# The last input unit of each FFN 2 block: split into high and low parts, with the low part on GpSimd

**Profiler page.** How to read it: one execution, slowest core, us unless ns; L and a number is a source line. 1 busy time by engine, 2 the same in 40 slices (tenths; PEclk the granted TensorE clock), 3 DMA queues, 4 the chain that set the end, 5 groups by cost and what they waited for, 6 DMA issues and landing times.

```text
span 707.4 us, 7916 instructions; the slowest of 8 cores (702.8 to 707.4 us)
## 1 busy us (share of the span) xinstructions
PE 695.7 (98%) x2967; PEld 515.5 (73%) x2967; DVE 388.8 (55%) x614; ACT 249.2 (35%) x321; POOL 225.6 (32%) x99
## 2 busy tenths in 40 slices
PE   9999999999999999999999889999999999999996
PEld 5878888888888888888887756777777655566664
DVE  5558564645555461111212755776654576888896
ACT  5622222222222222221223143533322344655575
POOL 0235444444534434344344445453442000000000
PEclk9899999999999999999999999999999999999999
DMA  8632322323222232322222463444656299999994
GB/s 238 218 119 65 115 89 90 106 87 106 89 90 89 83 108 82 93 98 85 98 89 90 133 183 123 178 171 134 221 183 237 94 306 338 341 320 335 325 334 162
DMA packets 33910, 113.99 MB, mean 161 GB/s; under 512 B 4432, under 2 KB 5168, under 8 KB 33872
## 3 DMA queue, kind: packets, MB, share of 16 engines
q1 hardware_dynamic: 31936, 110.66, 48.2%
q10 hardware_dynamic: 1936, 2.82, 1.2%
HBM read 112.38 MB, written 1.18 MB: 161 GB/s over the span
## 4 chain that ended last, share of the span: by engine, by line
PE 88%; DMA 7%; DVE 2%; issue 1%; ACT 1%; POOL 0%; SPq 0%; ACTq 0%; DVEq 0%
PE bank L666 85%; DMA raw<-f 5%; PE norm_bank L666 1%; DVE wL L1207 1%; DMA kst_s<-ck_t 1%; DMA raw<-mix 1%; PE bank L747 0%; PE bank L928 0%; DVE kst_s L1198 0%; POOL wL L660 0%; ACT wH L1010 0%; PE bank L897 0%; PE bank L889 0%; SPq L624 0%; DVE vtmp L1407 0%
## 5 line engine op out<-in xcount | busy, mean ns | idle before, releaser
L660 POOL TENSOR_TENSOR wL<-raw,wH 128x1024 fp32r<-128x1024 f32 (+1 forms) x93 | 223.0, 2404 | 309.7 <-ACT wH L1010 309.6
L1010 ACT ACTIVATE wH<-raw 128x1024 fp32r<-128x1024 f32 (+1 forms) x161 | 166.9, 1045 | 213.7 <-PE bank L666 122.2
L666 PE MATMUL bank<-hH,wH 128*128 128x512 f32 (+2 forms) x424 | 169.6, 400 | 2.2 <-POOL wL L660 2.2
L666 PE MATMUL bank<-hL,wH 128*128 128x512 f32 (+2 forms) x424 | 166.8, 393 | 0.0
L666 PE MATMUL bank<-hH,wL 128*128 128x512 f32 (+1 forms) x416 | 163.6, 393 | 0.0
L666 PEld LDWEIGHTS bank<-hH,wH 128*128 128x128 f32 (+1 forms) x424 | 80.2, 189 | 23.3 <-issue 4.3
L666 PEld LDWEIGHTS bank<-hL,wH 128*128 128x128 f32 (+1 forms) x424 | 80.3, 189 | 19.6 <-issue 1.0
L666 PEld LDWEIGHTS bank<-hH,wL 128*128 128x128 f32 x416 | 79.0, 190 | 18.5
L1207 DVE TENSOR_TENSOR wL<-raw,wH 128x1024 fp32r<-128x1024 f32 x68 | 81.6, 1223 | 17.3 <-ACT wH L1010 16.1
L666 PE MATMUL bank<-wH,hO 128*96 128x512 f32 x204 | 70.3, 426 | 0.2 <-DVE wL L1207 0.2
L666 PE MATMUL bank<-hidH,wH 128*128 128x512 f32 x176 | 69.8, 396 | 0.0
(11 more groups left out here) (265 smaller groups left out, 743.1 us busy)
## 6 DMA issues: line engine op xcount, KB each, us to landing
raw<-mix SPq DMA_DIRECT2D x74, 512.0 KB, 5.4
raw<-f SPq DMA_DIRECT2D x66, 512.0 KB, 17.4
raw<-f1i SPq DMA_DIRECT2D x38, 512.0 KB, 3.8
raw<-f1o SPq DMA_DIRECT2D x16, 448.0 KB, 3.3
raw<-f1o SPq DMA_DIRECT2D x8, 512.0 KB, 3.6
oraw<-open SPq DMA_DIRECT2D x7, 384.0 KB, 8.9
xT<-x SPq DMA_DIRECT2D x8, 256.0 KB, 8.6
tab<-table ACTq DMA_DIRECT2D x1, 674.5 KB, 6.9
```

Source lines behind the costliest of these rows:

```text
L660: pool.tensor_tensor(low[:, 0:n], raw[RAW_SLOT[u][0]][:, 0:n], high[:, 0:n].bitcast(F32), ALU.subtract).then_inc(s_low_pool, 1)
L666: return pe.matmul(out, lhsT, rhs, start=start, stop=stop, skip_group_check=True)
L1010: act.activation(wH[s][:, 0:n], raw[RAW_SLOT[u][0]][:, 0:n], ACT.Copy).then_inc(s_wH, 1)
```

**Old kernel.**

| what | value |
|---|---|
| time, median of 3 runs | 709.1 us (708.06 to 710.03) |
| profiled execution: its time, its span | 709.23 us, 707.4 us |
| spans of the 8 cores | 702.8 to 707.4 us |
| busy over the span: PE, DVE, ACT, POOL | 98%, 55%, 35%, 32% |
| POOL busy in the last nine of the 40 slices (from about 548 us) | 0 tenths |
| DMA busy in the slices from about 584 to 690 us | 9 tenths or more |

**Task.**

```python
def half_swiglu(x, norm_g, w_in, w_out):
    h = rmsnorm(x, norm_g)
    gate, up = jnp.split(h @ w_in, 2, axis=-1)
    return x + 0.5 * ((jax.nn.silu(gate) * up) @ w_out)

def macaron_layer(x, ffn1, mix, ffn2, ...):
    x = half_swiglu(x, *ffn1)
    x, s_gla, k_keep, v_keep = token_mixing(x, *mix, ...)
    x = half_swiglu(x, *ffn2)          # the change is in h @ w_in of this one
    return x, s_gla, k_keep, v_keep
```

**Patch.** The fourth unit of each of the 11 blocks of FFN 2's first product is no longer native. It gets a high part from ScalarE, like the others, and its low part from GpSimd; TensorE does the three products on it. The order of the units, their buffers and all else stay.

```diff
-NATIVE_PARTS = {"SQ": (1, 3), ..., "WO": (1, 3), "F2I": (3,)}
+NATIVE_PARTS = {"SQ": (1, 3), ..., "WO": (1, 3)}
...
+LAST_PARTS = {UNITS_OF["F2I", j][KD // KT_UNIT - 1] for j in range(NF2)}
+
+
 def low_on_pool(u):
 
-    return u < U_LATE or (U_LATE <= u < U_F2I and "." not in MIX_UNITS[u - U_MIX])
+    if u >= U_F2I:
+        return u in LAST_PARTS
+    return u < U_LATE or "." not in MIX_UNITS[u - U_MIX]
```

More of the change, by code:

```diff
@@ L189 @@
 STEPS, N_UNITS = program_order()
-NATIVE_PARTS = {"SQ": (1, 3), "GQ": (1, 3), "GR": (1, 3), "GA": (1, 3), "GB": (1, 3), "BS": (1, 3), "BG": (1, 3), "WO": (1, 3), "F2I": (3,)}
+NATIVE_PARTS = {"SQ": (1, 3), "GQ": (1, 3), "GR": (1, 3), "GA": (1, 3), "GB": (1, 3), "BS": (1, 3), "BG": (1, 3), "WO": (1, 3)}
 NATIVE = {units[0] for kind, name, units, b in STEPS if kind in NATIVE_PARTS and name[1] in NATIVE_PARTS[kind]}
```

**Predicted.** The prediction took TensorE, DMA and VectorE as close limits, with VectorE becoming the limit by waiting for GpSimd. From 709.1 us, 11 us more in the first product less 2 in the second gave 718 us, range 710 to 726.

**Outcome.** New time over old: 1.0165, so slower.

The changed kernel takes 720.33 us (median of 4 runs, 719.38 to 722.07) against 708.74 us before (4 runs): a ratio of 1.0165, 95% interval 1.0141 to 1.0189. It is slower by 11.6 us. The profiled execution has a span of 719.4 us on its slowest core; before it was 707.4 us.

A forecast was written before the change was run, and what follows sets the result against it.

The forecast's parts named there:

- What bounds the stage: TensorE, the DMA and VectorE close together: Where the change acts: TensorE and the DMA engines full, VectorE busy 17.23 of 20 us, GpSimd doing nothing.
- TensorE gains 3.7 us and little of it, 0 to 1 us, is kept: FFN 2's first product: eleven units drop from 1.72 to 1.38 us each; DMA share 1.00 leaves 0 to 1 us.
- ScalarE has room for 11 more copies: FFN 2's first product: ScalarE, busy 11.14 of 20 us, can take the eleven added copies.
- A VectorE operation with two SBUF operands waits until GpSimd is done, and reads of PSUM go on: From FFN 1 (2.78 us against 0.69), applied to VectorE's three low parts per FFN 2 block; PSUM reads hide some waiting.
- A block becomes 6.7 to 7.6 us and the first product costs 7 to 17 us more, taken as 11: FFN 2's first product: VectorE's 5.2 us plus 1.5 to 2.4 us waiting per block, over 11 blocks, makes VectorE the limit.
- The second product gives back 2 us, as its weights have landed: FFN 2's second product: weights landed ahead, TensorE no longer keeps the DMA's pace; about 2 us come back.
- The sum, 718 us in 710 to 726: Whole kernel: 709.1 + 11 - 2 = 718 us, range 710 to 726; slower given 0.84.
- The way to the other side, 708 us if GpSimd falls beside the tanh's wait and the PSUM reads: FFN 2's first product: VectorE's slack takes the rest, end follows DMA, about 708 us; chances given: same 0.10, faster 0.06.

**Why the prediction was right.**

The main cause, shown: the 11 new GpSimd subtractions hold up VectorE's subtractions of two SBUF operands, which made VectorE the limit of FFN 2's first product. The changed kernel measured 720.33 us against 708.74 us (ratio 1.0165); without the 11 subtractions it was level with the kernel before (1.0005); and the kernel before, given only 11 GpSimd subtractions whose result nobody reads, at the same place in VectorE's block, came to 1.0166.

- *What bounds the stage: TensorE, the DMA and VectorE close together.* Held. With the changed kernel less its 11 subtractions, ScalarE waits 25.5 us for weights and the DMA share is 0.98 or more from 600 to 700 us; with the 11 made by VectorE, VectorE is busy 19.58 of 20 us and the time is still that of before.
- *TensorE gains 3.7 us and little of it, 0 to 1 us, is kept.* Held: with the gain alone (split units, no GpSimd subtraction) the ratio was 1.0005, interval 0.9995 to 1.0015, so nothing that can be measured is kept.
- *ScalarE has room for 11 more copies.* Held by the same run, which has the copies.
- *A VectorE operation with two SBUF operands waits until GpSimd is done, and reads of PSUM go on.* Held. It was read from one stretch of FFN 1, where a 0.69 us operation took 2.78. In FFN 2 a pair of low parts took 4.59 us in place of 2.36. With unread GpSimd subtractions added to the kernel before, VectorE's operations that read PSUM kept their 0.41 and 0.48 us beside a running GpSimd operation. The Trainium skill says of the wait, in "SBUF — State Buffer", under "SBUF: two separate sides", that the port pair that the two engines share is locked for a whole instruction by whichever starts first, a GpSimd operation that reads SBUF or a VectorE one with two SBUF inputs, and the other "fully blocks". The trace agrees in both directions: VectorE's second low part waited some 2.2 us for GpSimd, and GpSimd's operation, 2.40 us when alone, lasted 3.39 us when it was released 0.11 us after VectorE had started a low part.
- *A block becomes 6.7 to 7.6 us and the first product costs 7 to 17 us more, taken as 11.* The mechanism and range held; the size taken was short. The block measured 7.38 us and the first product grew by 14.1 us. Taking 11 us means a wait of some 1.9 us a block, the rest of GpSimd's 2.40 us hidden under VectorE's PSUM reads. In eight of the blocks hardly any of it is hidden: GpSimd is released 0.11 us after VectorE starts its pair of low parts, so the wait is 2.2 us, and VectorE's own 5.2 us and this wait make the 7.4 us. With the release some 1.3 us earlier in VectorE's block, beside the PSUM reads, 11 subtractions of the same size added to the kernel before cost 0.28%, not 1.66%. The prediction did not place the start and only gave it a range.
- *The second product gives back 2 us, as its weights have landed.* Also mis-sized: 1.2 us (32.04 to 30.88). ScalarE's waiting for the DMA did go, from 32.8 to 0.2 us over both products. But 44 k-tiles of 0.69 us are 30.4 us, so TensorE's own work leaves hardly more to win. About half of the 1.2 us is not the weights' doing: before, the first k-tile of this product took 1.27 us in place of 0.69, as it stands behind the last pass of a native unit and at a granted clock of 0.90 (670 to 672 us). How much the weights give back also differs between executions: with the DMA setting the pace, this product took 34.1 us in the changed kernel less its subtractions and 32.5 us with the low parts on VectorE.
- *The sum, 718 us in 710 to 726.* Measured 720.33. The term for the first product was 3 us short and the one for the second 1 us too generous, so both errors point the same way. A first product that happened to start 1.0 us earlier offset part of them in the profiled execution; that is luck and no part of the mechanism.
- *The way to the other side, 708 us if GpSimd falls beside the tanh's wait and the PSUM reads.* It did not come true here, but it is no idle rival: a full-size subtraction released earlier cost only 2 us, and one of half the size nothing that can be measured (1.0002).

One thing the prediction did not consider: VectorE could have made these 11 low parts itself. It had looked like the engine without room, but with them on VectorE the time was 711.83 us, a ratio of 1.0001.

**What to carry to other kernels.**

Work moved to an idle GpSimd is not free for VectorE: price it as up to GpSimd's whole duration on VectorE wherever VectorE works on two SBUF operands, and compare with what VectorE would need for the work itself (here 2.1 us of waiting for each operation against 1.23 us of work). If it must be on GpSimd, look at what releases it: a start ahead of VectorE's reads of PSUM cut the wait from 2.2 to 1.3 us and the loss from 1.66% to 0.28%, and a start just behind the first of VectorE's SBUF operations paid nearly in full (2.2 of 2.40 us). A gain on TensorE in a stage where the engines wait for weights brought nothing here; read that from the waits, as the DMA share was about 1.00 in the slower kernel too, where nobody waited for them.

**What the runs showed of the hardware.**

- The loss has a threshold and a phase. Added to the kernel before, 11 unread GpSimd subtractions of half the size made VectorE wait about 0.5 us a block and cost nothing measurable (ratio 1.0002); of full size, they cost 0.28% where the wait was 1.3 us a block and 1.66% where, released later, it was 2.2 us.
- The bad phase reproduces itself. In the changed kernel TensorE waits for VectorE's held low part, its progress releases ScalarE's high part, and this releases GpSimd again just after VectorE starts its pair: eight of the 11 GpSimd operations last 3.35 to 3.39 us, 7.35 to 7.40 us apart.
- A GpSimd operation's span in the profile contains its own waiting: the same subtraction shows 2.40 us with VectorE out of the way and 3.39 us behind it. What it costs VectorE must be read on VectorE's side.
- A tiny VectorE operation waits as long as a large one. With the 11 unread full-size subtractions added to the kernel before, one of them ran from 613.52 to 616.38 us, and a VectorE operation on one value per partition, 0.15 us otherwise, took 2.37 us and ended with it:

```profile
613.52 2.86 POOL L665 TENSOR_TENSOR spare_out<-tab 128x1024 fp32r<-128x1024 f32 x1 [1.64 <-ACT wH L1021]
614.03 2.37 DVE L1298 TENSOR_TENSOR small<-small 96x1 f32<-96x1 f32 x1
```
